# Position mixing of a gating mixer spread between projection matmuls, and one tile of the second group kept and loaded elsewhere

## What was changed

Three things. In the gating mixer `sp_part` becomes a generator that gives back control after each head for 1.3 us of modelled time, and is spawned: that of the first column tile runs beside `v_part` of the second, that of the second beside `v_part` of the third, and that of the third beside `outp` of the first two. The layer norm of the values now waits for a free `vh` buffer, and `v_part` draws a pending norm to its end when no `vb` buffer is free. A tile has a slot of its own in `h`, `hs`, which is its index except for tile 7 of the second group: that one lives in slot 8, the sample's. It is loaded when the sample's last result has been stored, ahead of tiles 6 and 7 of the first group, and normalised 14 us of modelled time later. For the other tiles the pause between load and norm is 9.0 instead of 5.0.

```diff
@@ -280,6 +280,7 @@
         self.col = idx * 128
         self.n = n
         self.dly = None
+        self.hs = idx
         self.fold = P == 64
 
     @property
@@ -644,9 +645,9 @@
             while not RR.pools['xmb']:
                 yield None
             k = take('xmb')
-            p.op('dve', I.scalar_tensor_tensor(out=xmb[k][0:P, :], in0=h[0:P, t.idx, :], scalar=stt[0:P, a:a + 1],
+            p.op('dve', I.scalar_tensor_tensor(out=xmb[k][0:P, :], in0=h[0:P, t.hs, :], scalar=stt[0:P, a:a + 1],
                                                in1=gp[0:P, :], op0=ALU.mult, op1=ALU.mult),
-                 reads=[('h', t.idx), ('ss', a), gpid], writes=[('xmb', k)])
+                 reads=[('h', t.hs), ('ss', a), gpid], writes=[('xmb', k)])
             if dly is None:
                 p.dma('sp', [(xn[:, :, t.sl], xmb[k][0:P, :])], ('xt', k), reads=[('xmb', k)], writes=ids8('xn', t.idx), transpose=True)
                 give('xmb', k)
@@ -757,7 +758,7 @@
                 p.dma('sp', [(h8[pr, :], xs[:, cr]) for pr, cr in HALVES], ('x', 8), writes=[('h', 8)])
                 return
             src = xs[:, :] if t.idx == 8 else xp[g_ * GP + t.idx * 128:g_ * GP + (t.idx + 1) * 128, :]
-            p.dma('sp', [(h[0:t.P, t.idx, :], src)], ('x', t.idx), writes=[('h', t.idx)])
+            p.dma('sp', [(h[0:t.P, t.hs, :], src)], ('x', t.hs), writes=[('h', t.hs)] + (['msum', 'hi8'] if t.hs == 8 else []))
 
         def chain_first(g_, t):
             yield from pre(t, gpre, 'gpre', 1.0, 0.0)
@@ -765,9 +766,15 @@
         def chain_last(g_, t, ps, pids):
             dst = ys[:, :] if t.idx == 8 else yp[g_ * GP + t.idx * 128:g_ * GP + (t.idx + 1) * 128, :]
             yield from post(t, ps, pids, gpost, 'gpost', True, final=dst)
-            if g_ + 1 < NG and t.idx < 8:
+            if g_ + 1 < NG and t.idx == 8:
+                t7 = Tok(7, 128, 2)
+                t7.hs = 8
+                load_x(g_ + 1, t7)
+                yield 14.0
+                yield from pre(t7, gpre, 'gpre')
+            elif g_ + 1 < NG and t.idx < 7:
                 load_x(g_ + 1, t)
-                yield 5.0
+                yield 9.0
                 yield from pre(t, gpre, 'gpre')
 
         def load_gain(tile, tid, row):
@@ -783,6 +790,7 @@
         def need(nt):
             for t in nt.taus:
                 S.need(t.idx)
+                S.need(t.hs)
 
         def xn_ids(nt):
             return [('xn', t.idx, c) for t in nt.taus for c in range(8)]
@@ -1325,6 +1333,8 @@
 
             def v_ln(t, k, a, e):
                 P = t.P
+                while not RR.pools['vh']:
+                    yield None
                 i = take('vh')
                 vmap[t.idx] = i
                 m_ = stt[0:P, a:a + 1]
@@ -1365,6 +1375,10 @@
                                                     rhs=wv[:, k2, hf * 512:(hf + 1) * 512], start=(kc == 0), stop=(kc == 7)))
                         pe(fns, 4 * MM(512), ids8('xn', t.idx) + [wid], pids)
                         S.pump()
+                    for t_ in taus:
+                        if RR.pools['vb']:
+                            break
+                        S.need(('v', t_.idx))
                     k = take('vb')
                     a = scol()
                     e = scol()
@@ -1376,7 +1390,8 @@
 
             def sp_part(nt):
                 for t in nt.taus:
-                    S.need(('v', t.idx))
+                    while ('v', t.idx) in S.live:
+                        yield None
                 n = nt.n
                 np_ = nt.npr
                 for hh in range(8):
@@ -1403,19 +1418,20 @@
                              reads=[bid, 'TC', 'vT'], writes=[('sg', k)])
                     p.op('dve', I.tensor_tensor(out=xn[:, hh, nt.sl], in0=sg[k][:, 0:n], in1=ub[nt.idx % 2][:, hh, 0:n], op=ALU.mult),
                          reads=[('sg', k), ('ub', nt.idx % 2, hh)], writes=[('xn', t.idx, hh) for t in nt.taus])
-                    S.pump()
+                    yield 1.3
                 for t in nt.taus:
                     give('vh', vmap[t.idx])
 
             u_part(nts[0])
             v_part(nts[0])
             u_part(nts[1])
-            sp_part(nts[0])
+            S.spawn(('sp', 0), sp_part(nts[0]))
             v_part(nts[1])
+            S.need(('sp', 0))
             u_part(nts[2])
             w_free(*[(g_, 'cu', q) for q in range(4)])
             row_gains(12 + 3, 12 + 4)
-            sp_part(nts[1])
+            S.spawn(('sp', 1), sp_part(nts[1]))
             v_part(nts[2])
             w_free(*[(g_, 'cv', q) for q in range(4)])
             ykey = lambda t, c: ('xn', t.idx, c)
@@ -1435,9 +1451,11 @@
                     spawn_m(t, ps, pids)
 
             WS.slow = S.now + SLOW + 35.0
+            S.need(('sp', 1))
+            S.spawn(('sp', 2), sp_part(nts[2]), 6.0)
             outp(nts[0].taus, False)
-            sp_part(nts[2])
             outp(nts[1].taus, False)
+            S.need(('sp', 2))
             outp(nts[2].taus, True)
             p.inherit(G_ALL, new)
 
@@ -1740,6 +1758,8 @@
             taus = [Tok(i, 128, i // 3 if i < 6 else 2) for i in range(8)]
             if g_ == 0:
                 taus.append(Tok(8, 64, 2))
+            else:
+                taus[7].hs = 8
             taus[7].dly = 7.0
             nts = [NTile(0, 0, 384, 0, taus[0:3]), NTile(1, 384, 384, 0, taus[3:6]),
                    NTile(2, 768, 256, NS if g_ == 0 else 0, taus[6:])]
```

More of the change, by code:

```diff
@@ L732, in post @@
             yield 3.2
-            dst = h[0:P, t.idx, :] if final is None else tmp[k][0:P, :]
-            did = ('h', t.idx) if final is None else ('tmp', k)
+            dst = h[0:P, t.hs, :] if final is None else tmp[k][0:P, :]
+            did = ('h', t.hs) if final is None else ('tmp', k)
             p.op('dve', I.scalar_tensor_tensor(out=dst, in0=tmp[k][0:P, :], scalar=stt[0:P, a:a + 1],
-                                               in1=h[0:P, t.idx, :], op0=ALU.mult, op1=ALU.add),
-                 reads=[('tmp', k), ('ss', a), ('h', t.idx)], writes=[did])
+                                               in1=h[0:P, t.hs, :], op0=ALU.mult, op1=ALU.add),
+                 reads=[('tmp', k), ('ss', a), ('h', t.hs)], writes=[did])
             give('tmp', k)
@@ L745, in pre @@
                 return
-            a = sumsq(t.P, h[0:t.P, t.idx, :], [('h', t.idx)])
+            a = sumsq(t.P, h[0:t.P, t.hs, :], [('h', t.hs)])
             yield gap
@@ L1522, in chain_d @@
             else:
-                a = sumsq(P, h[0:P, t.idx, :], [('h', t.idx)])
+                a = sumsq(P, h[0:P, t.hs, :], [('h', t.hs)])
                 yield 3.0
@@ L1530, in chain_d @@
             for pr, cr in (HALVES if t.fold else ((slice(0, P), slice(0, D)),)):
-                p.op('dve', I.scalar_tensor_tensor(out=x32[pr, 0:W], in0=h[pr, t.idx, 0:W], scalar=stt[pr, a:a + 1],
+                p.op('dve', I.scalar_tensor_tensor(out=x32[pr, 0:W], in0=h[pr, t.hs, 0:W], scalar=stt[pr, a:a + 1],
                                                    in1=gpre[pr, cr], op0=ALU.mult, op1=ALU.mult),
-                     reads=[('h', t.idx), ('ss', a), 'gpre'], writes=[xid])
+                     reads=[('h', t.hs), ('ss', a), 'gpre'], writes=[xid])
             e = t.idx % 2
```

## What the kernel has to compute

```python
CHUNK, C_HEADS, C_HEAD_DIM, D_FF = 128, 8, 128, 2816

def chunk_spatial(v, ws, bs):              # position mixing
    ...
    wm = jnp.where(mask[None], ws, 0)      # (H, CHUNK, CHUNK), causal
    out = jnp.einsum("hij,bnjhc->bnihc", wm, vp) + bs.T[None, None, :, :, None]
    ...

def chunk_gmlp(x, w_in, ln_g, ln_b, ws, bs, w_out):     # mixer of layer 2
    z = jax.nn.gelu(x @ w_in, approximate=False)        # (B, L, 2E)
    u, v = jnp.split(z, 2, axis=-1)
    v = layernorm(v, ln_g, ln_b)
    s = chunk_spatial(v, ws, bs)
    return (u * s) @ w_out, v

def trunk(x, ...):
    h = x
    for i in range(4):
        f = swiglu(rmsnorm(h, g[0]), ffn_w_in[i, 0], ffn_w_down[i, 0])
        h = h + 0.5 * rmsnorm(f, g[1])
        m = mixer_i(rmsnorm(h, g[2]))
        h = h + rmsnorm(m, g[3])
        f = swiglu(rmsnorm(h, g[4]), ffn_w_in[i, 1], ffn_w_down[i, 1])
        h = h + 0.5 * rmsnorm(f, g[5])
```

## Baseline

| | |
|---|---|
| median of 3 runs | 4811.62 us (4799.86 to 5504.53) |
| the profiled execution's own time | 4813.87 us |
| its span, slowest core | 4812.3 us (cores: 4785.2 to 4812.3) |
| mean granted clock of the cores | 0.980 to 0.983 |
| TensorE busy | 4556.1 us, 95% |
| VectorE busy | 1711.1 us, 36% |
| ScalarE busy | 1206.1 us, 25% |
| GpSimd busy | 629.8 us, 13% |
| chain that ended last | PE 86%, DVE 4%, DMA 4%, issue 3%, ACT 2% |
| gating mixer, first group | about 1604 to 1730 us |
| step between the groups | about 2440 to 2530 us |
| gating mixer, second group | about 3970 to 4089 us |

### Its profile

One profiled execution on the slowest core, in us unless ns is written; L12 is line 12 of the kernel. 1 busy time (PEld: TensorE's weight loads), 2 busy tenths in 40 slices (PEclk: granted clock), 3 DMA queues, 4 the chain that ended last, 5 costly groups with the idle time before them and its releaser, 6 DMA issues.

```text
span 4812.3 us, 82045 instructions; the slowest of 8 cores (4785.2 to 4812.3 us)
## 1 busy us (share of the span) xinstructions
PE 4556.1 (95%) x30220; PEld 2721.1 (57%) x30386; DVE 1711.1 (36%) x2958; ACT 1206.1 (25%) x2355; POOL 629.8 (13%) x1098
## 2 busy tenths in 40 slices
PE   7987999999999989998999978999999998999999
PEld 5544656555555455554646555655665654656564
DVE  2245333264232452325222335232642235232522
ACT  2123222223121321214212213121232224221421
POOL 2111101011010110102101101010110112010210
PEclk9998999999999999999999989999999999999999
DMA  8567838466364563443547284654573736535261
GB/s 155 93 96 131 129 56 134 66 96 107 60 99 71 86 103 66 80 77 65 93 108 134 47 140 82 106 93 79 96 118 55 123 53 113 94 65 106 48 105 50
DMA packets 296470, 442.34 MB, mean 92 GB/s; under 512 B 159679, under 2 KB 204927, under 8 KB 296062
## 3 DMA queue, kind: packets, MB, share of 16 engines
q0 software_dynamic: 87696, 319.79, 41.8%
q1 hardware_dynamic: 208382, 117.29, 11.8%
HBM read 705.68 MB, written 18.60 MB: 151 GB/s over the span
## 4 chain that ended last, share of the span: by engine, by line
PE 86%; DVE 4%; DMA 4%; issue 3%; ACT 2%; SPq 1%; POOL 0%; DVEq 0%; ACTq 0%; POOLq 0%
PE ps L179 86%; DVE big L179 4%; ACT big L179 2%; DMA big<-wst 1%; DMA big<-xg 1%; DMA big<-xp 1%; SPq L135 1%; DMA xg<-big 1%; DMA big<-big 0%; POOL big L179 0%; DMA o_sp_n<-big 0%; SPq L133 0%; DVEq L78 0%; ACTq L78 0%; POOL big L135 0%
## 5 line engine op out<-in xcount | busy, mean ns | idle before, releaser
L179 PE MATMUL ps<-big 128*128 128x384 bf16 (+9 forms) x30220 | 4556.1, 321 | 246.8 <-DVE big L179 129.6
L179 PEld LDWEIGHTS ps<-big 128*128 128x128 bf16 (+3 forms) x30386 | 2721.1, 100 | 2081.3 <-issue 319.3
L179 DVE TENSOR_TENSOR big<-ps,big 128x384 bf16<-128x384 f32 (+9 forms) x1435 | 881.6, 615 | 1974.2 <-PE ps L179 1942.2
L179 ACT ACTIVATE big<-ps 128x384 f32<-128x384 f32 (+5 forms) x1504 | 837.5, 561 | 2751.8 <-PE ps L179 2714.8
L135 POOL DMA_DIRECT2D big<-wst x608 | 327.7, 555 | 2433.8 <-PE ps L179 2406.6
L179 DVE SCALAR_TENSOR_TENSOR big<-big 128x1024 f32<-128x1024 f32 (+8 forms) x567 | 581.9, 1030 | 156.2 <-POOL big L179 91.3
L179 ACT ACTIVATE big<-big 128x1024 bf16<-128x1024 f32 (+8 forms) x404 | 336.0, 846 | 830.1 <-DVE big L179 744.3
L179 POOL TENSOR_TENSOR big<-big 128x1 f32<-128x1 f32 (+1 forms) x434 | 289.3, 668 | 1677.4 <-DVE big L179 1676.7
L179 DVE TENSOR_SCALAR big<-big 128x1 f32<-128x1 f32 (+2 forms) x432 | 77.6, 181 | 770.6 <-ACT big L179 749.2
L179 DVE TENSOR_TENSOR big<-big 128x384 bf16<-128x384 f32 (+12 forms) x116 | 77.5, 671 | 61.3 <-ACT big L179 23.4
L179 DVE SCALAR_TENSOR_TENSOR big<-big,ps 128x384 bf16<-128x384 f32 (+1 forms) x64 | 27.7, 432 | 69.0 <-PE ps L179 51.0
(11 more groups left out here) (6 smaller groups left out, 1.2 us busy)
## 6 DMA issues: line engine op xcount, KB each, us to landing
big<-wst POOLq DMA_DIRECT2D x608, 512.0 KB, 9.8
big<-gains SPq DMA_DIRECT2D x52, 512.0 KB, 10.5
big<-xg SPq DMA_DIRECT2D x48, 284.0 KB, 7.2
big<-xp SPq DMA_DIRECT2D x16, 512.0 KB, 5.4
yp<-big SPq DMA_DIRECT2D x16, 512.0 KB, 2.7
big<-xg SPq DMA_DIRECT2D x16, 283.0 KB, 10.0
xg<-big SPq DMA_DIRECT2D x32, 96.0 KB, 5.0
big<-xgs SPq DMA_DIRECT2D x12, 256.0 KB, 7.0
```

Of the source, the lines that this page charges most:

```text
L179: return lambda e: getattr(e, name)(*args, **kwargs)
```

## Expected

TensorE was taken to bound the kernel, so only its idle and half-clock time could be won: 12 + 3 + 9 = 24 us, from 4811.6 to 4787 us, range 4764 to 4807 us.

## Measured

New time over old: 0.9959, so close to no change.

The changed kernel took 4790.31 us, median of 20 runs, against 4805.91 us for the kernel before in its 20 runs. In some executions of every kernel the cores of one die or of both run at a lower granted clock and are some per cent slower, so all ratios here are of the others alone, while the medians are of all 20. By that ratio, 0.9959 (95% interval 0.9944 to 0.9973), the change takes off 4805.91 x 0.0041 = 20 us, with an interval of 13 to 27 us. The profiled execution has a span of 4780.6 us on its slowest core, and 4758.6 to 4780.6 us over the cores. The table is of the slowest core of each profile, core 4 before and core 1 after.

The account below looks back on a forecast made before the run.

Parts of the forecast that it names:

- its two parts: The gating mixers, 12 us of stops plus 3 us for the clock, and the step between the groups, 9 us.
- The mechanism at the step: Between the groups, a loaded tile's square held ScalarE 8.98 us before the square freeing a PSUM pair; TensorE waited 6.89 us.
- The step was sized at 9 us: Step from first to second group: 8.0 us idle and about 2 us of matmuls won, less 1 for later tiles.
- less 1 for later tiles: At the step between the groups: 1 us taken off the 10 us gain, for later tiles.
- the last tile's load leaving the tail: At the step: with the longer pause, part of what gives back 8.0 us idle and about 2 us of matmuls.
- The gating mixers were sized at 15 us: Mixers of both groups: 12 us from TensorE's idle time of 24 us, and 3 us from the clock.
- half of the stops goes away: Both gating mixers: spreading heads between projection matmuls wins 12 of 24 us idle; VectorE's work stays, so some stops return.
- the forecast's 3 us for the clock: Late mixer stretches, clock 0.86 and 0.89: of roughly 3 us lost in each, 3 us together are won back.
- The way in which it could have ended slower: Mixer: value norm awaiting the last head's buffer forces heads out at four points, some 6 us each; about 4827 us.

## Afterwards

### Why the sum came out right, and its two parts did not

**The main cause.** Of the 20 us, 12.4 came from the step between the two groups, by the profiled executions, and 10.5 of these from a single number: the pause between a tile's load and its norm, 9.0 instead of 5.0 us of modelled time. With that number alone changed in the kernel before, the step (from the last activation of the first group's last in-projection to the 60th of the second group) took 222.1 us on every core, where it had taken 232.6 us; with the whole change it takes 220.2 us. With the mixer alone changed it took 231.1 us. The two gating mixers gave about 5 us together. The other 2 to 3 us are not assigned; the timed gain itself is known only to 13 to 27 us.

**The mechanism at the step was forecast, and it held.** ScalarE works through its instructions in order. In the kernel before, the square of a freshly loaded tile was put in before the square of the next finished down projection, and waited 8.98 us for its data. Here is the timeline of all engines of the kernel before at that place:

```profile
2488.99 1.02 ACT L179 ACTIVATE big<-ps 128x1024 bf16<-128x1024 f32 x1 [0.20 <-PE ps L179]
...
2491.68 4.94 PE L179 MATMUL ps<-big 128*64 128x512 bf16 x44 [1.04 <-DVE big L179]
2492.86 1.24 SPq L133 DMA_TRANSPOSE big<-big  x1
2494.19 0.53 SPq L135 DMA_DIRECT2D yp<-big  x1
2494.77 0.43 SPq L135 DMA_DIRECT2D big<-xp  x1
...
2500.43 1.02 ACT L179 ACTIVATE big<-ps 128x1024 bf16<-128x1024 f32 x1 [0.20 <-ACT big L179]
...
2501.75 1.23 DVE L179 TENSOR_TENSOR big<-ps,big 128x1024 f32<-128x1024 f32 x1
```

The load of `xp` goes out at 2494.77 us, after a transpose and a store in the same queue; the loaded tile's square begins at 2499.08 us, the square of the down projection at 2500.43 us, the product that frees its PSUM pair at 2501.75 us, and TensorE goes on at 2503.51 us. Yet on core 4 seven loaded tiles in a row had such a wait on ScalarE, of 7.54 to 10.61 us, and only one stopped TensorE for long. The reason lies in the row of 4.94 us: the sample's 64 positions take half the matmul time of another tile (9.50 us), so TensorE, which has two pairs in turn, asked for the pair of tile 5 that much earlier. With a whole tile there, the stop of 6.89 us would have been some 2.3 us, by an estimate from these rows. A wait that the other tiles hide came out where the work was short. The Trainium skill, page "PSUM — Partial Sum Buffer", section "Engine vs sequencer instructions", says that the queues of ScalarE, VectorE and GpSimd are strictly first in, first out; the rows above agree, with a finished projection's square beginning 0.20 us after what stood ahead of it and not before.

**The step was sized at 9 us and gave 12.4.** The forecast took 8.0 us of idle time and 2 us of slow matmuls from core 4, less 1 for later tiles. Core 4 itself got 11.1 us (231.3 to 220.2): the clock was at 0.50 for the first 5.6 us of work after the stop, which costs 2.8 us and not 2, since the matmuls there came every 0.43 us and not 0.46, and nothing was lost on later tiles. And core 4 was one of the least disturbed: the median of the cores was at 10.1 us of idle time in the step, against 8.3 us on core 4. On cores 3, 6 and 7 the kernel before had a second stop, of 3.83, 4.18 and 2.84 us, some 40 us later, which core 4 did not show: the last tile's square waited 9.04 us on core 6 for its load, and the transposes of that tile, which stand in TensorE's order, waited for it. Timeline of core 6, kernel before:

```profile
2535.79 1.06 ACT L179 ACTIVATE big<-big 128x1024 bf16<-128x1024 f32 x1 [9.04 <-DMA big<-xp]
...
2539.45 5.79 PE L179 MATMUL ps<-big 128*128 128x128 bf16 x24 [4.18 <-DVE big L179]
```

It made the step 235 to 238 us long on those cores, and 231 to 233 us on the others. With the pause alone the step is 222.1 us on every core. The forecast took 1 us off for later tiles; instead something was to be had there.

The last 1.9 us, from 222.1 to 220.2, the forecast put down to the last tile's load leaving the tail. The traces show another way: in its new slot that tile is transposed by a DMA and no longer by TensorE, which with the longer pause alone still stopped for 1.27 us until ScalarE had copied the transposed tile.

**The gating mixers were sized at 15 us and gave about 5.** The forecast took half of the 24 us of idle time, and 3 us for the clock. A mixer's stage, counted from the load of ScalarE's activation table at its start into the next projection, includes a wait for a load of weights that differs from core to core in every kernel (1.4 to 7.6 us in the first mixer), with the old mixing as with the new. Without it, and by the means over the cores of all kernels with either mixing, the first mixer's stage fell from 219.2 to 217.9 us and the second's from 196.6 to 192.4 us: 1.3 and 4.1 us. The stretch behind the first mixer was also 1.9 us shorter in the two kernels with the new mixing; why is open. The mixer alone, timed as a whole, gave 0.9992 of before, with an interval of 0.9960 to 1.0025, which holds anything from 12 us lost to 19 us won.

The step that failed was "half of the stops goes away". Here are the stops of the first mixer on core 4, before (the first is the wait for weights),

```profile
1625.59 21.53 PE L179 MATMUL ps<-big 128*128 128x512 bf16 x131 [7.61 <-DMA big<-wst]
1649.42 20.34 PE L179 MATMUL ps<-big 128*128 128x512 bf16 x135 [2.31 <-DVE big L179]
1670.88 22.18 PE L179 MATMUL ps<-big 128*128 128x512 bf16 x106 [1.12 <-DVE big L179]
...
1699.64 0.53 PE L179 MATMUL ps<-big 128*128 128x128 bf16 x3 [2.04 <-DVE big L179]
1701.02 0.54 PE L179 MATMUL ps<-big 128*128 128x128 bf16 x3 [0.84 <-DVE big L179]
1703.59 0.53 PE L179 MATMUL ps<-big 128*128 128x128 bf16 x3 [2.04 <-DVE big L179]
1704.46 8.11 PE L179 MATMUL ps<-big 128*128 128x512 bf16 x31 [0.33 <-issue]
1714.97 15.21 PE L179 MATMUL ps<-big 128*128 128x512 bf16 x79 [2.40 <-DVE big L179]
```

and after:

```profile
1617.08 43.29 PE L179 MATMUL ps<-big 128*128 128x512 bf16 x272 [1.56 <-DMA big<-wst]
1661.62 4.12 PE L179 MATMUL ps<-big 128*128 128x512 bf16 x25 [1.24 <-ACT big L179]
1666.98 10.27 PE L179 MATMUL ps<-big 128*64 128x512 bf16 x49 [1.24 <-ACT big L179]
1679.71 11.75 PE L179 MATMUL ps<-big 64*128 64x64 bf16 x55 [2.46 <-DVE big L179]
1693.99 5.55 PE L179 MATMUL ps<-big 128*128 128x512 bf16 x19 [2.53 <-DVE big L179]
1701.77 3.61 PE L179 MATMUL ps<-big 128*128 128x512 bf16 x16 [2.23 <-DVE big L179]
1707.39 13.31 PE L179 MATMUL ps<-big 128*128 128x512 bf16 x64 [2.01 <-DVE big L179]
```

With the stop of 4.00 us before the mixing's matmuls, and without the wait for weights, they sum to 15.1 us before and 11.7 us after: 3.4 us less, not half. And not even that became time: on this core the stage without the wait for weights is only 1.0 us shorter (217.9 to 217.0), in part because the clock was low for 10.2 us of TensorE's work instead of 7.5; the rest is open. The matmuls that wait have changed: small mixing matmuls in a row before, now mostly 512-column ones, those of the projection, which need a PSUM pair. VectorE has the same work as before, and where the third tile's mixing and the output projection meet it has little room: after the change it was busy for 34.06 of the 40 us from 1670 to 1710 us, where it had been 31.52. Two runs bear on the cause, each one execution. With the third tile's heads in one burst again, in the otherwise changed kernel, the mixers were only 0.6 and 1.4 us longer, the wait for weights taken off. With VectorE's operations for a head cut to one, and the order left as it is, the late stops fell from 9.2 to 3.6 us and the mixers became 8.7 and 5.2 us shorter. So VectorE's operations in the mixing set what is left of the late stops, by their sum or by the longer chain for each head. The busy share alone would not have shown it: with the fewer operations VectorE was busy for 35.73 of the same 40 us, for TensorE got more done in them (36.27 us busy instead of 30.76).

**What the clock gave, it gave in the second mixer.** A low clock costs time only while TensorE works. In the second mixer its work at the low clock fell from 8.7 to 4.2 us (median of the cores), which is worth 2.2 us at half speed, and the idle time fell by 1.5 us (12.0 to 10.5). The granted clock over 140 us around that mixer was 0.95 to 0.98 on the cores before and 0.98 to 1.00 with the mixer alone changed. In the first mixer the time at the low clock fell from 17.1 to 13.7 us, but the part of it in which TensorE worked was 10.7 us before and 12.8 us after, so nothing was won. So the forecast's 3 us for the clock stand against some 2 us; what it had much too high were the stops, at 12 us against 3.4 us in the first mixer's rows and 1.5 us in the second's stage.

**The way in which it could have ended slower did not come.** It was that the norm of the next values waits for the last head's buffer and forces the remaining heads out, at a cost of some 6 us at each of four points. Apart from the wait for weights, no stop of TensorE in the first mixer is longer than 3.12 us on any core (2.53 us in the rows above), and in the second the longest is 3.89 us, which VectorE ends.

The errors went in opposite directions, 3.4 us too little at the step and about 10 us too much in the mixers, and the sum of 24 us against the measured 20 hid them. That the sum came out near is luck; that the step works by ScalarE's order is not.

### What to carry to other kernels

Where an engine works in order, look for an operation that waits for a load and stands ahead of one that frees a buffer; moving it a few microseconds back cost nothing here, and the place that paid was that with the shortest work between two buffers. Spreading a burst helped only as far as the engine behind it had room: do not size it from the stops in sight, but test it with a run that leaves some of that engine's work out. Look at all cores before sizing a stop, since a late load may stop some of them and not others. And before a stage's length is put down to a change, take off the waits in it that differ between cores of one execution, as the wait for weights did here.

### What the runs showed of the hardware

- TensorE's clock was back at its upper level only some time after a stop. After the 6.89 us of idle time at the step, the granted clock was 0.50 up to 2509 us, 5.6 us after TensorE had gone on at 2503.51 us, and 1.00 after. In that time its weight loads, one for each matmul of 512 columns, came every (2505.64 - 2503.51) / 5 = 0.426 us, at 1.2 GHz; with only the pause lengthened the squares of two finished tiles came 2480.51 - 2471.01 = 9.50 us apart, and a tile has 44 such matmuls, which makes 0.216 us each at 2.4 GHz. The Trainium skill, page "TensorE: Matmul & The Clock Gate", section "Wait — 56ns, not 53.3ns?", gives 426.7 ns and 215.7 ns from start to start of 512 columns at the two clocks; the traces agree.
- The sample tile's 44 matmuls of 512 columns, each with 64 columns of weights, took 4.94 us, 0.112 us each, about half of the 0.216 us of the others. They go in pairs to the two halves of the PSUM partitions, and two of one pair thus ran at the same time. This made the sample tile so short that the wait showed.
- The wait for a freshly loaded tile was unequal between cores of one execution: with tile 7 moved to the sample's slot and the pause left at 5.0, a load that core 6 issued at 2511.83 us released its square at 2527.12 us, 15.3 us later, and TensorE stopped there for 5.64 us; on core 4 of the same execution the same load took from 2505.20 to 2513.16 us, 8.0 us, and there was no such stop. What set the difference was not tried.
